# Router fed from the transposed residual, expert rows scaled by ScalarE and modulated by GpSimd

**Profiler page.** One profiled execution on the slowest core, in us unless ns is written; L12 is line 12 of the kernel. 1 busy time (PEld: TensorE's weight loads), 2 busy tenths in 40 slices (PEclk: granted clock), 3 DMA queues, 4 the chain that ended last, 5 costly groups with the idle time before them and its releaser, 6 DMA issues.

```text
span 2126.4 us, 22372 instructions
## 1 busy us (share of the span) xinstructions
PE 1767.1 (83%) x8799; PEld 861.5 (41%) x8799; DVE 508.7 (24%) x973; ACT 381.4 (18%) x622; POOL 118.3 (6%) x199
## 2 busy tenths in 40 slices
PE   5998897999985887787888399979968888888884
PEld 3445666544443332233332145658732222222221
DVE  2223755201234010000100323861141000000002
ACT  3321336300010000000000245362010000000001
POOL 0000000000000000000000100000001000000000
PEclk8999998999985999999999799999978999999897
DMA  9756473312230999999999811324446999999993
GB/s 356 219 196 226 176 253 105 119 63 69 119 138 23 406 410 410 404 414 414 410 411 420 301 49 60 119 60 159 146 193 240 420 421 419 417 415 417 415 417 150
DMA packets 115166, 562.36 MB, mean 264 GB/s; under 512 B 14168, under 2 KB 16392, under 8 KB 82336
## 3 DMA queue, kind: packets, MB, share of 16 engines
q1 hardware_dynamic: 93088, 516.86, 61.4%
q0 software_dynamic: 11424, 30.96, 4.8%
q10 hardware_dynamic: 10592, 13.65, 1.8%
HBM read 546.68 MB, written 21.04 MB: 267 GB/s over the span
## 4 chain that ended last, share of the span: by engine, by line
PE 55%; DMA 31%; DVE 7%; ACT 3%; issue 2%; SPq 1%; POOLq 0%; DVEq 0%; ACTq 0%; POOL 0%
PE ps L597 52%; DMA ring<-in_w_up 29%; DMA ring<-in_w_ada 1%; PE ps L803 1%; SPq L569 1%; DMA scr<-expert_outputs,scr 0%; PE ps L606 0%; DVE scr L1734 0%; SPq L551 0%; DVE scr L1319 0%; DVE scr L1735 0%; DVE scr L1321 0%; PE ps L909 0%; ACT scr L1172 0%; DVE scr L1426 0%
## 5 line engine op out<-in xcount | busy, mean ns | idle before, releaser
L597 PE MATMUL ps<-ring,scr 128*32 128x512 f32 (+2 forms) x2240 | 590.9, 648 | 121.8 <-DMA ring<-in_w_up 117.7
L597 PE MATMUL ps<-scr 128*128 128x128 f32 (+5 forms) x2072 | 369.9, 466 | 92.0 <-DVE scr L1710 38.2
L597 PEld LDWEIGHTS ps<-ring,scr 128*32 128x32 f32 (+2 forms) x2240 | 188.5, 140 | 519.6 <-issue 483.1
L597 PE MATMUL ps<-xT,ring 128*128 128x512 f32 (+1 forms) x896 | 328.1, 523 | 8.0 <-ACT scr L1061 4.6
L597 PEld LDWEIGHTS ps<-scr 128*64 128x64 f32 (+3 forms) x2072 | 169.2, 154 | 239.6 <-issue 183.3
L1706 DVE TENSOR_TENSOR scr<-scr,ps 128x256 f32<-128x256 f32 x64 | 26.9, 421 | 875.9 <-ACT scr L1224 875.9
L597 PEld LDWEIGHTS ps<-xT,ring 128*128 128x128 f32 x896 | 172.4, 193 | 156.1 <-issue 142.4
L597 PE MATMUL ps<-ring,xT 128*128 128x512 f32 (+1 forms) x448 | 171.7, 540 | 6.6 <-issue 6.6
L1224 ACT ACTIVATE scr<-ps 128x256 f32<-128x256 f32 x64 | 24.5, 383 | 632.0 <-PE ps L597 632.0
L597 PEld LDWEIGHTS ps<-ring,xT 128*128 128x128 f32 x448 | 84.5, 192 | 84.4 <-issue 81.5
L1228 ACT COPY scr<-ps 128x512 f32<-128x512 f32 x64 | 37.5, 585 | 355.8 <-PE ps L597 355.8
(11 more groups left out here) (236 smaller groups left out, 1072.4 us busy)
## 6 DMA issues: line engine op xcount, KB each, us to landing
scr<-in_w_down SPq DMA_DIRECT2D x64, 2048.0 KB, 22.9
ring<-in_w_gate SPq DMA_DIRECT2D x64, 2048.0 KB, 17.5
ring<-in_w_up SPq DMA_DIRECT2D x64, 2048.0 KB, 22.8
ring<-in_w_ada SPq DMA_DIRECT2D x24, 2048.0 KB, 11.3
ring<-in_w_in SPq DMA_DIRECT2D x20, 2048.0 KB, 8.5
scr<-mod_rows POOLq DMA_DIRECT2D x16, 512.0 KB, 5.7
ring<-in_w_out SPq DMA_DIRECT2D x4, 2048.0 KB, 11.1
expert_outputs<-scr ACTq DMA_DIRECT2D x64, 128.0 KB, 8.0
```

The source lines that it names most:

```text
L597: return pe.matmul(o, a, b, start=first, stop=last)
```

**Starting point.**

| what | us |
|---|---|
| time, median of 3 runs | 2131.63 (2128.33 to 2133.18) |
| the profiled execution | 2128.53 |
| its span | 2126.4 |
| TensorE busy | 1767.1 (83%) |
| VectorE busy | 508.7 (24%) |
| ScalarE busy | 381.4 (18%) |
| GpSimd busy | 118.3 (6%) |
| DMA, mean over the span | 264 GB/s |

**Reference program.**

```python
def rmsnorm(x, g):
    xf = x.astype(F32)
    y = xf * lax.rsqrt(jnp.mean(xf * xf, axis=-1, keepdims=True) + EPS)
    return (y * g.astype(F32)).astype(x.dtype)
...
    h = h + g1 * merge(pl, a_l, b_l)             # merge ends with "@ w_out"
    xl2 = rmsnorm(h, norm2_g) * (1.0 + sc2) + sh2  # latent stream
    xc2 = rmsnorm(hc, norm2_g) * (1.0 + csc2) + csh2  # context stream, layer 0 only
    y = hier_moe(tokens, ...)                    # tokens: rows of xl2 and xc2
    h = h + g2 * y
...
def hier_moe(xf, w_rg, b_rg, w_re, b_re, w_gate, w_up, w_down):
    glog = (xf @ w_rg).astype(F32) + b_rg.astype(F32)      # 4 groups
    elog_all = (xf @ w_re).astype(F32) + b_re.astype(F32)  # 32 experts
    # top group, two best experts in it, rows gathered by expert, SwiGLU experts
```

**Patch.** The residual itself is turned, tile by tile, between the matmuls of the projection's second half, and copied to `xT`. The norm's gain and the scale of the modulation are multiplied into two copies of the router's weights (one for each stream), the shift of the modulation goes through the router's weights once for each stream and joins the bias, and the inverse root of the mean square multiplies the logits. For this the modulation's scale and shift and the gain are also loaded by columns (`mod2c`, five loads for a layer). The rows that are stored for the experts are scaled by ScalarE and then multiplied and added to by GpSimd; VectorE did both before. The squares are summed with a junk output at another place.

```diff
--- before.py
+++ after.py
@@ -241,6 +241,10 @@
         wr = area(8, 8 + KD * 36 / KB).rearrange("p (k n) -> p k n", k=KD)
         rb = area(9.25, 9.25 + 36 / KB)
 
+        wrm = area(9.4375, 11.6875).rearrange("p (s k n) -> p s k n", s=2, k=KD)
+        rbm = area(11.6875, 11.6875 + 72 / KB).rearrange("p (s n) -> p s n", s=2)
+        mod2c = area(100, 100 + 40 / KB).rearrange("p (j k) -> p j k", j=5)
+        sqj = area(12, 16)
         aT = area(24, 32).rearrange("p (k t) -> p k t", k=4)
         bT = area(0, 8).rearrange("p (k t) -> p k t", k=4)
         probs = area(48, 56).rearrange("p (b v n) -> p b v n", b=2, v=B_KV)
@@ -316,7 +320,8 @@
 
         counts = dict(
             modulation_slice_done=12, mod_rows_ready=2, mod_turned=1, mod_columns_ready=1, x_modulated=KD,
-            mod_stored=64, gate1_in=32, mod2_in=80, gate2_in=32, router_in=64, gain_rows_in=32, head_gain_in=16,
+            mod_stored=64, gate1_in=32, mod2_in=80, gate2_in=32, router_in=144, gain_rows_in=32, head_gain_in=16,
+            router_scaled=1, router_shift_done=1, rows_scaled=NT, norm2_inverse=1,
             projection_done=28, projection_evacuated=28, softplus_ready=2, key_exponent_ready=2, bound_gap_ready=0,
             bound_log_ready=0, decay_scanned=2, key_ready=2, level_gap=2 * LEVELS, level_exp=2 * LEVELS,
             level_ready=1 + LEVELS, level_scored=1 + LEVELS, level_kept=1 + LEVELS, state_gap=2,
...
@@ -862,27 +869,52 @@
                         ins.then_inc(branch_done.sem, 1)
 
 
+                s2 = nrm[2 * L + 1]
+
+                def turn_residual(i):
+                    pe.wait_ge(*residual_added.at(L, nt + i + 1))
+                    if i:
+                        pe.wait_ge(*s2.at("copied", i))
+                    for k in range(KD):
+                        ins = pe.transpose(ps[:, 5 + k // 4, (k % 4) * P:(k % 4 + 1) * P], h[:, tiles[i], tk(k)], ident)
+                    ins.then_inc(s2.sem("turned"), 1)
+
+                def logits(i):
+                    pe.wait_ge(*s2.at("copied", i + 1))
+                    for k in range(KD):
+                        ins = mm(ps[:, 4, i * 36:(i + 1) * 36], xT[:, k, tk(tiles[i])], wrm[:, stream(tiles[i]), k, :],
+                                 k == 0, k == KD - 1)
+                    if i == nt - 1:
+                        ins.then_inc(logits_done.sem, 1)
+
                 pe.wait_ge(*merged.at(L, 2 * KD))
                 n = 0
                 for half in range(2):
                     w = slot3(take(f"out{half}"), KD)
-                    for t in tiles:
+                    for i, t in enumerate(tiles):
                         if n >= 4:
                             pe.wait_ge(*residual_added.at(L, n - 3))
                         for k in range(KD):
                             ins = mm(ps[:, n % 4, :], mT[:, k, tk(t)], w[:, k, :], k == 0, k == KD - 1)
                         ins.then_inc(residual_done.sem, 1)
                         n += 1
-
-
-                pe.wait_ge(*residual_added.at(L, n))
-                turn_norm(L, 1, tiles)
-                pe.wait_ge(*nrm[2 * L + 1].at("copied", nt))
-                pe.wait_ge(*router_in.at(L, 64))
-                for i, t in enumerate(tiles):
-                    for k in range(KD):
-                        ins = mm(ps[:, 4, i * 36:(i + 1) * 36], xT[:, k, tk(t)], wr[:, k, :], k == 0, k == KD - 1)
-                ins.then_inc(logits_done.sem, 1)
+                        if half:
+                            if i:
+                                turn_residual(i - 1)
+                            if i >= 2:
+                                logits(i - 2)
+                    if half == 0:
+
+                        pe.wait_ge(*router_scaled.at(L, 1))
+                        for st in range(stream(tiles[0]), 2):
+                            for k in range(KD):
+                                ins = mm(ps[:, 7, st * 36:(st + 1) * 36],
+                                         mod2c[:, 2 + st, k:k + 1].broadcast_to([P, P]), wr[:, k, :], k == 0, k == KD - 1)
+                        ins.then_inc(router_shift_done.sem, 1)
+                if nt > 1:
+                    logits(nt - 2)
+                turn_residual(nt - 1)
+                logits(nt - 1)
 
                 pe.wait_ge(*choices_ready.at(L, 1))
                 for i in range(nt):
@@ -999,7 +1031,8 @@
                 link(act.activation(stat[:, n, 2, 0:1], ones[:, 0:1], ACT.Sqrt))
                 for i, t in enumerate(tiles):
                     ready(i)
-                    ins = act.activation(xn[1][1], h[:, t, :], ACT.Square, accum_out=stat[:, n, 0, t:t + 1])
+                    ins = act.activation(xn[1][1] if n % 2 == 0 else sqj, h[:, t, :], ACT.Square,
+                                         accum_out=stat[:, n, 0, t:t + 1])
                     if i < len(tiles) - 1:
                         link(ins)
                 ins.then_inc(s.sem("squares"), 1)
@@ -1210,8 +1243,24 @@
                         act.wait_ge(*merged.at(L, n - 1))
                     act.activation(sgm[:, n % 2, 0:nq], ps[:, 4 + n % 2, 0:nq], ACT.Sigmoid).then_inc(merge_sigmoid.sem, 1)
 
-                norm(2 * L + 1, tiles, lambda i: act.wait_ge(*residual_added.at(L, nt + i + 1)))
-                copy_turned(2 * L + 1, tiles)
+                s2 = nrm[2 * L + 1]
+
+                def copy_residual(i):
+                    act.wait_ge(*s2.at("turned", i + 1))
+                    act.copy(xT[:, :, tk(tiles[i])], ps[:, 5:7, :].rearrange("p b (k n) -> p (b k) n", k=4)
+                             ).then_inc(s2.sem("copied"), 1)
+
+                def residual_in(i):
+                    if i:
+                        copy_residual(i - 1)
+                    act.wait_ge(*residual_added.at(L, nt + i + 1))
+
+                act.wait_ge(*router_scaled.at(L, 1))
+                norm(2 * L + 1, tiles, residual_in)
+                copy_residual(nt - 1)
+                act.wait_ge(*norm2_inverse.at(L, 1))
+                for i, t in enumerate(tiles):
+                    act.mul(xn[1][i], h[:, t, :], stat[:, 2 * L + 1, 3, t:t + 1]).then_inc(rows_scaled.sem, 1)
                 act.wait_ge(*route_pre.at(L, 1))
                 act.activation(grp[:, 2, 0:nt, :], grp[:, 1, 0:nt, :], ACT.Exp)
                 act.activation(one[:, 5, 0:nt], one[:, 4, 0:nt], ACT.Exp).then_inc(route_exp.sem, 1)
...
@@ -1296,7 +1345,11 @@
                     link(dve.memset(stat[:, n, 1, 0:a], 1.0))
                 dve.tensor_scalar(stat[:, n, 1, a:], stat[:, n, 0, a:], 1.0 / D, EPS, ALU.mult, ALU.add).then_inc(s.sem("mean"), 1)
                 dve.wait_ge(*s.at("root", 1))
-                link(dve.reciprocal(stat[:, n, 3, :], stat[:, n, 2, :]))
+                ins = dve.reciprocal(stat[:, n, 3, :], stat[:, n, 2, :])
+                if done is None:
+                    link(ins)
+                else:
+                    ins.then_inc(done, 1)
 
             def norm_factors(L, tiles, mod_in):
 
@@ -1311,14 +1364,8 @@
                 for i, t in enumerate(tiles):
                     if i >= len(xn[which]):
                         dve.wait_ge(*s.at("turned", i - 1))
-                    xx = xn[which][i % len(xn[which])]
-                    st = stream(t)
-                    if which == 0:
-                        dve.tensor_scalar(xx, h[:, t, :], stat[:, n, 3, t:t + 1], None, ALU.mult).then_inc(s.sem("ready"), 1)
-                        continue
-                    link(dve.scalar_tensor_tensor(xx, h[:, t, :], stat[:, n, 3, t:t + 1], ab[:, st, 0, :],
-                                                  ALU.mult, ALU.mult))
-                    dve.tensor_tensor(xx, xx, ab[:, st, 1, :], ALU.add).then_inc(s.sem("ready"), 1)
+                    dve.tensor_scalar(xn[which][i % len(xn[which])], h[:, t, :], stat[:, n, 3, t:t + 1], None,
+                                      ALU.mult).then_inc(s.sem("ready"), 1)
 
             def modulate_columns(L):
 
@@ -1575,10 +1622,20 @@
                         link(dve.tensor_tensor(s_, s_, u_, ALU.mult))
                         dve.tensor_tensor(mT[:, m, q0:TOKENS], mT[:, m, q0:TOKENS], s_, ALU.add).then_inc(merged.sem, 1)
                 norm_factors(L, tiles, mod2_in)
+                dve.wait_ge(*router_in.at(L, 144))
+                for st in range(stream(t0), 2):
+                    link(dve.scalar_tensor_tensor(mod2c[:, st, :], mod2c[:, st, :], 1.0, mod2c[:, 4, :], ALU.add, ALU.mult))
+                    ins = dve.tensor_tensor(wrm[:, st], wr, bc(mod2c[:, st, :], [P, KD, 36]), ALU.mult)
+                ins.then_inc(router_scaled.sem, 1)
 
                 dve.wait_ge(*gate1_in.at(L, 32))
                 n = 0
                 for half in range(2):
+                    if half:
+                        dve.wait_ge(*router_shift_done.at(L, 1))
+                        for st in range(stream(t0), 2):
+                            ins = dve.tensor_tensor(rbm[:, st, :], ps[:, 7, st * 36:(st + 1) * 36], rb, ALU.add)
```

(26 more changed lines are left out.)

**After the run.** Run time stayed within half a per cent, up by 0.17%.

The kernel after the change takes 2132.39 us (median of 20 runs, 2128.86 to 2137.36), the kernel before 2128.89 us (median of 20 runs). The ratio is 1.0017, with a 95% interval of 1.001 to 1.0023: slower by some 3.5 us, where 20 us less was forecast.

A forecast was written before the change was run, and what follows sets the result against it. The prediction took one serial chain, projection to first gather, to bound the kernel around the change. Gains of 12 us (layer 0) and 8.6 us (layer 1) total 20.6 us, giving 2111 us, range 2104 to 2121.

The forecast's parts named there:

- Routing itself is unchanged: Behind the logits, both layers: the routing instructions keep their old time, so nothing is added to or taken from the gain.
- GpSimd's 2.3 us an instruction, hidden behind the routing with no slack: Expert rows, layer 0: eight GpSimd operations of 2.3 us end some 27 us behind the last matmul, stored by about 35.
- The 36 us forecast for the gather: Layer 0: the gather, issued at 672.6 before, moves to some 36 us behind the last projection matmul.
- Logits 12 us sooner in layer 0 and 8.6 us in layer 1: Last projection matmul to logits: 16.4 against 28.5 us in layer 0, 10.2 against 18.8 in layer 1.
- full clock for every tile: TensorE, if kept busy: a tile's turn about 1.0 us and its logits about 1.8 us, halving those rows.
- What the chain loses or gains leaves the end one for one: Projection to first gather: the weight stream waits for a freed slot, so time the chain loses leaves the end fully.
- The strongest way to the other side: GpSimd needs 5 us an operation; gather waits over 20 us longer in layer 0, some 9 in layer 1; slower 0.06.
- Slowed VectorE routing: Named within the strongest way to the other side, together with the gather's waits: the kernel then takes 2142 us.

**Why the prediction was wrong.**

**The cause of the outcome.** The router's part of the change is a gain, and GpSimd's arithmetic on the expert rows costs more than that gain. GpSimd's eight multiplies and adds in layer 0 and four in layer 1 (2.35 us each) run beside VectorE's routing, a chain of short instructions in which every one waits for the one before. VectorE instructions of 0.17 or 0.29 us took 1.2 to 2.9 us, ending with the GpSimd instruction that ran. The routing grew from 27.4 to 42.6 us in layer 0 and from 19.2 to 25.5 us in layer 1, 21.5 us in all, against 17.3 us by which the logits came sooner. With the GpSimd arithmetic left out and all else kept (the rows are then stored unmodulated), the kernel took 2111.35 us against 2126.68 before (ratio 0.9929). With the arithmetic on half of the columns, 2121.36 us; with it replaced by fills that last as long but read nothing, 2116.16 us. With the router's part alone and the rows made by VectorE as before, nothing left out, 2114.41 us.

The Trainium skill, page "SBUF — State Buffer", section "SBUF: two separate sides", says that VectorE and GpSimd share a pair of ports as an exclusive lock and not as a split of bandwidth: a VectorE instruction in a two-port mode or with two inputs in SBUF (the latter only against a GpSimd instruction that reads SBUF) and a GpSimd instruction shut each other out for a whole instruction. The runs agree with most of it: VectorE was held until a GpSimd instruction ended (2.35 us, 1.27 us with half the columns); two-input instructions were held by multiplies and adds but not by fills (0.17 and 0.29 us); one-input ones (TENSOR_SCALAR) were held by fills as well (2.80 us instead of 0.17), though no view shows whether they ran in a two-port mode. The other direction no run here shows: GpSimd's multiplies and adds took 2.34 to 2.38 us throughout.

**The routing takes as long as before ("Routing itself is unchanged").** This is the step that failed. The same instructions were priced at their old lengths although another engine had been put to work beside them. The routing took 15.2 us more in layer 0 and 6.3 us more in layer 1, where 0.4 and 0.2 us more were forecast for the scaling of the logits.

**GpSimd's 2.3 us an instruction, hidden behind the routing with no slack.** The size was right: 2.35 us. The Trainium skill, page "GPSIMD Engine Reference", section "Elementwise — side-by-side cycle accounting", has 4497 ns for an add of 2048 columns; half of it, as an estimate for 1024 columns, is 2.25 us, and the trace agrees to 0.1 us. In layer 0 the last GpSimd instruction ended at 654.65, 29.9 us behind the last projection matmul (27 forecast), and the stores had landed by 658.06, when GpSimd went on. That was hidden, as forecast: even with the routing at its old 27.4 us behind the logits of 635.40 the table of slots would have come only at 662.8 (it came at 678.0), and GpSimd was done with stores and clear at 659.86. The 36 us forecast for the gather are 37 by the forecast's own terms, 9.1 us to the logits and 27.8 of routing, which changes nothing. But "hidden" was asked only of the rows' own deadline, not of what they do to the engine that is on the path.

**Logits 12 us sooner in layer 0 and 8.6 us in layer 1.** The direction was right and the size too large: 10.7 and 6.6 us (against 12.5 and 8.8 us without the 0.4 and 0.2 us of VectorE's scaling, which lie behind the logits). The forecast took full clock for every tile, 1.0 us a turn and 1.8 us a tile's logits, if TensorE was kept busy. All but the last tile had it (0.87 and 1.75 us in layer 0, 0.89 and 1.98 in layer 1); the last one was turned and multiplied at half clock in both layers, 1.54 and 3.65 us in layer 0, 1.73 and 3.64 in layer 1, which is 2.6 and 2.8 us more than at the full-clock times of layer 0. That is more than the whole shortfall of 1.8 and 2.2 us; other terms, as the turns at full clock, came out a little smaller.

**What the chain loses or gains leaves the end one for one.** Held, within 3 us: the two stages lost 4.2 us by the traces and the kernel 3.5 us. In the kernels without GpSimd arithmetic, with half of it, with fills in its place, and with the router's part alone the stages gained 17.7, 8.0, 13.0 and 13.1 us and the times 15.3, 5.3, 10.5 and 12.3 us. Where the missing 1 to 3 us go is not shown.

**The strongest way to the other side.** It was that GpSimd needs 5 us an instruction and the gather waits for the rows. The time did end on the other side, yet by another way: at 2.35 us an instruction and with no wait for the rows. "Slowed VectorE routing" was named there, but given only some 2 us (2111 plus 20 plus 9 is 2140, and 2142 was named).

**What to carry to other kernels.**

Work moved to GpSimd is not free because GpSimd is idle: ask what VectorE does meanwhile. Beside a serial chain of short VectorE instructions, GpSimd instructions that read SBUF can cost most of their length (here 21.5 us of added routing for twelve of 2.35 us), so such work belongs where VectorE waits or has nothing on the path. Here the best kernel that leaves nothing out takes the sooner logits and lets VectorE make the rows as before: 2114.41 us against 2126.68. A fill that waits for a store can also slide into such a chain when the work before it moves: GpSimd's old clear of the gather buffer cost that kernel 1.7 us in layer 1. When a profile shows a short instruction at ten times its usual length, look which GpSimd instruction ended just before it did.

**What was not expected of the hardware.**

Size does not protect: in the kernel with fills, a one-input VectorE instruction on 128 x 2 elements, 0.17 us in the kernel before, took 1.63 us (1573.97 to 1575.60) beside a GpSimd fill that ended at 1575.58. In the kernel after, a reduction and the logits' scaling, with one of its tensor inputs in PSUM, ran at their usual length while GpSimd multiplied and added: 0.17 us at 636.18, and 0.74 us for four at 635.40, under GpSimd's instruction of 635.25 to 637.59.

Two of the seven held instructions of layer 0 began 0.4 us before the GpSimd instruction with whose end they end (638.07 and 638.50, 649.49 and 649.88), while GpSimd was issuing a store. So it is not simply the one that starts first in the trace that runs, as far as GpSimd's starts can be trusted there. The issue of DMAs alone held no two-input instruction: with the arithmetic left out, one at 634.46 and one at 634.67 took 0.17 us each while GpSimd issued loads (634.12 to 635.18). Why the two of 638.07 and 649.49 waited already is not shown.

TensorE's granted clock fell in the kernel after from 1.00 (2.4 GHz) up to 629.0 to 0.52 (mostly 1.2 GHz) from 629.0 to 635.4 in layer 0, although the engine had been busy without a break since 562: the stretch from 614.0 to 629.0 shows 15.0 us busy of 15.0. What it did in the last 3.5 us before was the logits of two tiles, matmuls of 36 columns each behind a weight load of 128 x 128. The first idle time of over 1 us came only afterwards, at 630.66. The matmuls for the shift, 32 of the same form from 589.99 on (3.66 us), left the clock at 1.00; there, matmuls of 512 columns followed. In what way these belong together was not tried.
